# Scores masked, scaled and reduced in one VectorE pass; turned P of the MLA heads emptied by VectorE; low parts of the output weights at other places

**Profiler page.** The page is one execution under the profiler, slowest core; times in us unless marked ns, Lnnn a source line. Parts: engine busy times, 40 slices in busy tenths (PEclk is TensorE's granted clock), DMA queues, the critical chain, the costliest instruction groups (busy, mean ns, idle before and its releaser), DMA issues.

```text
span 1476.9 us, 17986 instructions
## 1 busy us (share of the span) xinstructions
PE 1427.5 (97%) x6705; PEld 1177.5 (80%) x6705; DVE 1177.6 (80%) x1003; ACT 959.4 (65%) x835; POOL 8.4 (1%) x49
## 2 busy tenths in 40 slices
PE   7899999999979899999999999999999999999998
PEld 6778788887757788888888888878888888888886
DVE  5984545446895799899898899879888988888986
ACT  5574533344564677777777777767776776777774
POOL 2000000000000000000000000000000000000000
PEclk9999999999999899999999999999999999999999
DMA  8404755375403599999999999989999999999993
GB/s 276 155 30 154 245 183 187 115 233 173 171 27 103 189 388 364 367 368 376 335 353 379 370 347 376 377 294 366 376 365 358 372 375 309 373 377 355 369 377 113
DMA packets 181604, 421.56 MB, mean 285 GB/s; under 512 B 9240, under 2 KB 12364, under 8 KB 181516
## 3 DMA queue, kind: packets, MB, share of 16 engines
q1 hardware_dynamic: 178460, 418.56, 79.1%
q0 software_dynamic: 560, 1.59, 0.4%
q10 hardware_dynamic: 2496, 0.23, 0.1%
HBM read 419.28 MB, written 1.06 MB: 285 GB/s over the span
## 4 chain that ended last, share of the span: by engine, by line
PE 83%; DVE 10%; ACT 3%; issue 3%; DMA 1%; ACTq 0%; DVEq 0%
PE ps L1672 25%; PE ps L1674 25%; PE ps L1673 25%; DVE w_lo L1027 2%; PE ps L2037 2%; DVE w_lo L1430 2%; ACT w_hi L641 1%; PE ps L2003 1%; DVE h L1559 1%; DVE work L1136 1%; PE ps L1772 1%; ACT w_hi L878 1%; PE ps L1779 0%; PE ps L2015 0%; PE ps L2014 0%
## 5 line engine op out<-in xcount | busy, mean ns | idle before, releaser
L1430 DVE TENSOR_TENSOR w_lo<-raw,w_hi 128x2048 fp32r<-128x2048 f32 x336 | 768.1, 2289 | 107.9 <-ACT w_hi L878 107.2
L878 ACT ACTIVATE w_hi<-raw 128x2048 fp32r<-128x2048 f32 x336 | 644.8, 1919 | 244.7 <-PE ps L1674 244.6
L1672 PE MATMUL ps<-w_hi,xT_hi 128*128 128x512 f32 (+2 forms) x1312 | 515.6, 393 | 14.8 <-issue 4.1
L1674 PE MATMUL ps<-w_hi,xT_lo 128*128 128x512 f32 (+2 forms) x1312 | 508.5, 388 | 0.0
L1673 PE MATMUL ps<-w_lo,xT_hi 128*128 128x512 f32 (+2 forms) x1312 | 507.4, 387 | 0.0
L1672 PEld LDWEIGHTS ps<-w_hi,xT_hi 128*128 128x128 f32 x1312 | 247.3, 189 | 67.9 <-issue 8.8
L1674 PEld LDWEIGHTS ps<-w_hi,xT_lo 128*128 128x128 f32 x1312 | 247.1, 188 | 51.0
L1673 PEld LDWEIGHTS ps<-w_lo,xT_hi 128*128 128x128 f32 x1312 | 247.6, 189 | 47.3
L1672 PE MATMUL ps<-w_hi,hT_hi 128*128 128x512 f32 (+1 forms) x548 | 214.7, 392 | 2.4 <-DVE hT_lo L1041 2.4
L1027 DVE TENSOR_TENSOR w_lo<-raw,w_hi 128x2048 fp32r<-128x2048 f32 (+4 forms) x65 | 138.3, 2137 | 98.1 <-ACT w_hi L641 97.9
L1674 PE MATMUL ps<-w_hi,hT_lo 128*128 128x512 f32 (+1 forms) x548 | 213.0, 389 | 0.0
(11 more groups left out here) (264 smaller groups left out, 717.0 us busy)
## 6 DMA issues: line engine op xcount, KB each, us to landing
raw<-in_od_ex_gate_dram SPq DMA_DIRECT2D x112, 1024.0 KB, 5.8
raw<-in_od_ex_up_dram SPq DMA_DIRECT2D x112, 1024.0 KB, 6.3
raw<-in_od_ex_down_dram SPq DMA_DIRECT2D x112, 1024.0 KB, 6.1
raw<-in_od_w_qkv_dram SPq DMA_DIRECT2D x12, 1024.0 KB, 5.2
raw<-in_ev_ff_gate_dram SPq DMA_DIRECT2D x10, 1024.0 KB, 5.2
raw<-in_ev_ff_up_dram SPq DMA_DIRECT2D x10, 1024.0 KB, 6.0
raw<-in_ev_ff_down_dram SPq DMA_DIRECT2D x10, 1024.0 KB, 5.0
raw<-in_ev_w_in_dram SPq DMA_DIRECT2D x5, 1024.0 KB, 8.8
```

What stands on the lines that cost most here:

```text
L878: act.activation(w_hi[:, (DENSE + q) % SPLIT, :], raw[:, r, :], ACT.Copy).then_inc(hi_ready, 1)
L1430: dve.tensor_tensor(w_lo[:, k, :], raw[:, raw_of(DENSE + q), :], w_hi[:, k, :].bitcast(F32), ALU.subtract).then_inc(lo_ready, 1)
L1672: pe.matmul(out, x_hi, hi, start=start, stop=False)
L1674: return pe.matmul(out, x_lo, hi, start=False, stop=stop)
```

**Starting point.**

| what | value |
|---|---|
| time, median of 3 runs | 1477.59 us (1477.2 to 1478.73) |
| the profiled execution's own time | 1479.04 us |
| span of its profile | 1476.9 us |
| PE busy | 1427.5 us (97%) |
| DVE busy | 1177.6 us (80%) |
| ACT busy | 959.4 us (65%) |
| chain that ended last | PE 83%, DVE 10%, ACT 3%, issue 3%, DMA 1% |
| mean granted clock of TensorE | 0.991 |

**Computes.**

```python
# layer 0, MLA heads (8) and band heads (8, with a relative bias)
s = (q_nope @ k_nope + q_rot @ k_rot) * scale          # MLA
s = q @ k * dh ** -0.5 + bias                          # band
p = softmax(where(mask, s, -inf)); out = p @ v
h = h + y @ ev_w_out; h = h + swiglu(rmsnorm(h))
# layer 1, differential attention (8 heads of 2 score maps)
s = q @ k * dh ** -0.5; p = softmax(where(mask, s, -inf))
a = p[:, :, 0] - lam * p[:, :, 1]; out = a @ v
o = rmsnorm(out, g_sub) * (1 - lam_init)
h = h + o @ od_w_out; h = h + moe_top2_of_8(rmsnorm(h))
```

**Patch.**

- The scores of a unit are taken from PSUM in two instructions, one for each query tile, which add mask or bias, multiply by the negated factor and keep the running minimum. The result in SBUF is the negated score and the minimum the negated maximum; ScalarE's exponential has a scale of -1. The two reductions and the semaphore `scores_read` between are gone; TensorE's wait for a free score bank is on `max_ready`. The band heads' bias is multiplied by the root of the head width beforehand.
- The turned P of the 8 MLA heads is emptied by VectorE, that of all others by ScalarE as before, with a semaphore of its own.
- In layer 1 the low parts of output units 1 and 2 were made at steps 8 and 9 of VectorE's loop; unit 1 is now made at step 4, unit 2 after the loop, between `low_y(1, 0)` and `output_norm(1)`.
- `keep_busy` in layer 1's loop issues 2 matmuls a step instead of 3.

```diff
@@ -359,12 +359,12 @@
         q_turned = sem("q_turned")
         k_turned = sem("k_turned")
         scores_psum = sem("scores_psum")
-        scores_read = sem("scores_read")
         max_ready = sem("max_ready")
         exp_done = sem("exp_done")
         diff_done = sem("diff_done")
         p_psum = sem("p_psum")
         p_turned = sem("p_turned")
+        p_turned_mla = sem("p_turned_mla")
         pv_done = sem("pv_done")
         outputs_ready = sem("outputs_ready")
         y_ready = sem("y_ready")
@@ -691,10 +691,11 @@
             def exponentials(u, unit, s, slot):
                 act.wait_ge(max_ready, unit + 1)
-                act.activation(s[:, slot, 0:P], s[:, slot, 0:P], ACT.Exp,
+                act.activation(s[:, slot, 0:P], s[:, slot, 0:P], ACT.Exp, scale=-1.0,
                                bias=negmax[:, u, 0:1], accum_out=psum_l[:, u, 0:1])
-                act.activation(s[:, slot, P:384], s[:, slot, P:384], ACT.Exp,
+                act.activation(s[:, slot, P:384], s[:, slot, P:384], ACT.Exp, scale=-1.0,
                                bias=negmax[:, u, 1:2], accum_out=psum_l[:, u, 1:2]).then_inc(exp_done, 1)
             def turn_p(head, pt):
@@ -778,7 +779,7 @@
                     split_to(out0 + i // 3)
                 if i < A_HEADS + B_HEADS:
                     exponentials(i, i, s0, i % S0)
-                if i >= TURN_LAG:
+                if i >= A_HEADS + TURN_LAG:
                     turn_p(i - TURN_LAG, pt0)
             turn_y(0, 0)
             turn_y(0, 1)
@@ -1132,13 +1133,17 @@
                 if slot_head is not None:
                     dve.wait_ge(p_psum, slot_head + 1)
-                for a, n, rows in added:
-                    ins = dve.scalar_tensor_tensor(out=s[:, slot, a:a + n], in0=ps[:, score_bank(unit % 16), a:a + n], scalar=factor,
-                                                   in1=rows, op0=ALU.mult, op1=ALU.add)
-                ins.then_inc(scores_read, 1)
-                dve.wait_ge(scores_read, unit + 1)
-                dve.tensor_reduce(negmax[:, u, 0:1], s[:, slot, 0:P], AX.X, ALU.max, negate=True)
-                dve.tensor_reduce(negmax[:, u, 1:2], s[:, slot, P:384], AX.X, ALU.max, negate=True).then_inc(max_ready, 1)
+                for t, (a, n) in enumerate(((0, P), (P, T))):
+                    ins = dve.tensor_tensor_reduce(out=s[:, slot, a:a + n], in0=ps[:, score_bank(unit % 16), a:a + n], in1=added[t],
+                                                   scale=-factor, scalar=3e38, op0=ALU.add, op1=ALU.min, accum_out=negmax[:, u, t:t + 1])
+                ins.then_inc(max_ready, 1)
+            def turn_p(head, pt):
+                dve.wait_ge(p_psum, head + 1)
+                if head >= 2:
+                    dve.wait_ge(pv_done, head - 1)
+                dve.tensor_copy(pt[:, head % 2, :], ps[:, 2 + head % 2, 0:384]).then_inc(p_turned_mla, 1)
             def low_y(layer, half):
@@ -1233,7 +1238,8 @@
             project("in", 0, u0, EVEN_IN, range(1, UP_AFTER))
             dve.wait_ge(bias_landed, 16 * B_HEADS)
             for head in range(B_HEADS):
-                dve.tensor_tensor(bias[:, head, :], reversed_keys(head, 0, T), mask[:, P:384], ALU.add)
+                dve.scalar_tensor_tensor(out=bias[:, head, :], in0=reversed_keys(head, 0, T), scalar=B_DH ** 0.5, in1=mask[:, P:384],
+                                         op0=ALU.mult, op1=ALU.add)
             dve.wait_ge(unit_used, AT["ukv", 0, 0] + 1)
             for t in range(TT):
                 for m in range(2):
@@ -1309,11 +1315,13 @@
                 if u in (6, 9, 12):
                     split_to(out0 + u // 3 - 1)
                 if u < A_HEADS:
-                    added, factor = [(0, 384, mask[:, :])], A_QK ** -0.5
+                    added, factor = (mask[:, 0:P], mask[:, P:384]), A_QK ** -0.5
                 else:
                     row = bias[:, u - A_HEADS, :]
-                    added, factor = [(0, P, row[:, P:T]), (P, T, row)], B_DH ** -0.5
+                    added, factor = (row[:, P:T], row), B_DH ** -0.5
                 scores(u, u, s0, u % S0, factor, added, u - S0 if u >= S0 else None)
+                if TURN_LAG <= u < A_HEADS + TURN_LAG:
+                    turn_p(u - TURN_LAG, pt0)
                 if u in (10, 14):
                     head_outputs(0, (u - 10) // 4)
             for g in (2, 3):
@@ -1394,10 +1402,10 @@
             for i in range(C_HEADS + DIFF_LAG):
                 if i < C_HEADS:
                     for m in range(2):
-                        scores(2 * i + m, 16 + 2 * i + m, s1, (2 * i + m) % S1, C_DH ** -0.5, [(0, 384, mask[:, :])],
+                        scores(2 * i + m, 16 + 2 * i + m, s1, (2 * i + m) % S1, C_DH ** -0.5, (mask[:, 0:P], mask[:, P:384]),
                                16 + i - S1 // 2 if i >= S1 // 2 else None)
-                if i >= C_HEADS - 1:
-                    split_to(AT["out1", 0, 0] + i - C_HEADS + 2)
+                if i == C_HEADS // 2:
+                    split_to(AT["out1", 0, 0] + 2)
                 if i >= DIFF_LAG:
                     difference(i - DIFF_LAG)
                 if i in (7, 9):
@@ -1418,6 +1426,7 @@
             for g in (2, 3):
                 head_outputs(1, g)
             low_y(1, 0)
+            split_to(AT["out1", 0, 0] + 3)
             output_norm(1)
             low_y(1, 1)
             split_to(DENSE)
@@ -1760,7 +1769,7 @@
             def scores(unit, q, k):
                 if unit % 16 >= len(SCORE_BANKS):
-                    pe.wait_ge(scores_read, unit - len(SCORE_BANKS) + 1)
+                    pe.wait_ge(max_ready, unit - len(SCORE_BANKS) + 1)
                 b = score_bank(unit % 16)
                 pe.matmul(ps[:, b, 0:P], q(0), k(P), start=True, stop=True)
                 pe.matmul(ps[:, b, P:384], q(1), k(T), start=True, stop=True).then_inc(scores_psum, 1)
@@ -1771,10 +1780,18 @@
                 for n in range(count):
                     pe.matmul(ps[:, 7, :], xT_hi[:, n, 0:P], xT_hi[:, 0:2, :].rearrange("p c n -> p (c n)"), start=True, stop=True)
+            def wait_turned(head):
+                if head < A_HEADS:
+                    pe.wait_ge(p_turned_mla, head + 1)
+                else:
+                    pe.wait_ge(p_turned, head - A_HEADS + 1)
             def turn_p(head, ready, count, s, slot):
                 pe.wait_ge(ready, count)
                 if head >= 2:
-                    pe.wait_ge(p_turned, head - 1)
+                    wait_turned(head - 2)
                 for n in range(3):
                     ins = pe.transpose(ps[:, 2 + head % 2, n * P:(n + 1) * P], s[:, slot, n * P:(n + 1) * P], ident[:, :])
                 ins.then_inc(p_psum, 1)
@@ -1784,7 +1801,7 @@
                 head = 16 * layer + n
                 bank, at = output_bank(layer, n)
                 per = 2 if layer else 4
-                pe.wait_ge(p_turned, head + 1)
+                wait_turned(head)
                 if n % per == 0 and n >= 2 * per:
                     pe.wait_ge(outputs_ready, 4 * layer + n // per - 1)
@@ -1968,7 +1985,7 @@
                 if TURN_LAG <= i < C_HEADS + TURN_LAG:
                     n = i - TURN_LAG
                     turn_p(16 + n, diff_done, n + 1, s1, 2 * n % S1)
-                keep_busy(3)
+                keep_busy(2)
                 if i >= VALUE_LAG:
                     n = i - VALUE_LAG
                     weigh_values(1, n, pt1, lambda t: u1[:, t, 2 * C_MIX + n * P:2 * C_MIX + (n + 1) * P], 2 * C_DH)
```

**Forecast.** TensorE was taken to bound the expert and dense parts and layer 0's loop, VectorE layer 1's loop. Gains of 0.5 + 3.5 + 2.2 = 6.2 us gave 1471.4 us, 8 times in 10 between 1466.5 and 1476.5.

**Effect.** New time over old: 0.9919, so faster.

| | before | changed |
|---|---|---|
| time, median | 1478.16 us (1477.2 to 1479.11, 4 runs) | 1466.08 us (1464.9 to 1467.73, 4 runs) |
| ratio, 95% interval | | 0.9919 (0.9902 to 0.9936) |
| span of the profile | 1476.9 us | 1462.8 us |
| PE / DVE / ACT busy | 1427.5 / 1177.6 / 959.4 us | 1420.9 / 1164.8 / 955.5 us |
| mean granted clock | 0.991 | 0.994 |

The kernel is 12.1 us faster, about twice the 6.2 us of the forecast and just under its range.

What follows compares the result with a forecast made beforehand.

Steps and rivals of the forecast that it cites:

- VectorE is the limit in layer 1's loop, TensorE in layer 0's: Both score loops: VectorE busy 21.91 of 24 us in layer 1, TensorE all 30 us of layer 0's steady stretch.
- 0.5 had been predicted: Start of layer 0's loop, where TensorE first waits for exponentials: a gain of about 0.5 us.
- VectorE saves 0.3 to 0.5 us per unit: Layer 1's loop: both reductions go, reading the minimum costs 0.2 to 0.4 us; 5 to 8 us over 16 units.
- TensorE takes over as the limit before all of it is seen, I count 3.5 us: Layer 1's loop: of VectorE's 5 to 8 us only 3.5 us show, even with a third of the fillers gone.
- What follows only starts earlier: Everything behind layer 1's loop: it only starts earlier, with no term of its own in the 6.2 us sum.
- The low parts (2.2 us predicted): End of layer 1's loop: two low parts of 2.20 us leave the chain, about 2.2 us come back, 2.2 gained.
- the way to lose: Layer 1's loop and output projection: fewer fillers prolong the slow clock, some 10 us more TensorE work; slower given 0.09.
- left alone: Expert and dense parts: held by TensorE and untouched by the change, so no gain was counted there.

**Why the gain was twice as large as predicted.**

**Main cause.** The one-pass scores are the main cause. With them alone the kernel took 1466.13 us (ratio to the kernel before 0.9927, 0.9901 to 0.9953), the changed kernel 1466.08 (0.9919, 0.9902 to 0.9936). VectorE set the period of a step in layer 1's loop; a score unit took 1.11 us of it before and 0.56 us after. From the first score to the last weighed values the loop fell from 37.8 to 30.8 us by the pass alone, and to 29.0 us with the whole change, where the prediction had 3.5 us for the pass and 2.2 for the low parts.

**"VectorE is the limit in layer 1's loop, TensorE in layer 0's" was right.** In layer 0 TensorE is busy for 30.00 of 30 us after as before; the loop there lost 1.2 us in its filling part, 0.7 with the pass alone, where 0.5 had been predicted. With ScalarE emptying the turned P again the loop was 0.5 us longer, so that part of the change is worth half a microsecond in the loop.

**"VectorE saves 0.3 to 0.5 us per unit" was too low.** It saves 1.11 - 0.56 = 0.55 us, 8.8 us on 16 units. The estimate charged 0.2 to 0.4 us per unit for reading the minimum out, figures that came from no row. The reads take 83 ns each but start with the next pass, so they add nothing to the period. The Trainium skill says on the page "VectorE: DVE Perf Modes", section "Two Vector instructions with no wait between them", that an operation which also writes out its accumulator is two instructions; the trace agrees, with 64 such reads of 81 to 88 ns.

**"TensorE takes over as the limit before all of it is seen, I count 3.5 us" is the step that failed.** With the pass alone 7.0 of the 8.8 us arrived. The order of limits was right for some of the steps only. In steps 0 and 1 TensorE does set the distance, 1.8 us instead of 2.2. From step 2 to step 5, before values are weighed, VectorE remains the limit: 2.24 to 2.27 us a step instead of some 3.35, as in the trace with the pass alone (two steps that follow each other; the second unit of each lies between):

```profile
415.68 0.28 DVE L1135 CUSTOM_DVE_ANT_0 work<-ps,mask 128x128 f32<-128x128 f32 x1
...
417.95 0.29 DVE L1135 CUSTOM_DVE_ANT_0 work<-ps,mask 128x128 f32<-128x128 f32 x1
```

In the later ones TensorE does become the limit, at 2.7 to 2.9 us a step. This is a limit with three of the matmuls that nobody reads (fillers, `keep_busy`) a step, and the third counts: with it put back into the changed kernel the loop was 1.8 us longer and the time 1469.39 instead of 1466.08 us. How 3.5 us were counted the prediction doesn't say. The number is close to the 24 - 20.55 = 3.45 us in which TensorE was idle in the window that it quotes, and that busy time was measured at a clock of 0.86. It shrinks when the clock rises. Over the whole loop, before and with the pass alone (us, busy us of PE, PEld, DVE, ACT and POOL, granted clock, DMA share, GB/s):

```profile
409.79:447.63 37.84, 29.53 (x174) 21.70 (x175) 33.77 (x87) 22.50 (x77) 0.00 (x0) 0.91 0.18 56
...
408.97:439.85 30.88, 25.95 (x175) 19.18 (x175) 25.73 (x103) 21.40 (x77) 0.00 (x0) 1.00 0.22 69
```

The same matmuls keep TensorE busy for 29.53 us at a clock of 0.91 and for 25.95 us at 1.00. The clock did not make the old loop long by itself: its steps took some 3.35 us also where the clock was 1.00, and one step of 3.93 us stands in its slow stretch.

**"What follows only starts earlier" failed too.** It put what lies behind the loop at nothing. From the last weighed values to the experts' first gather the profiled executions took 39.3 us before and 36.9 changed, and a part of the experts 1.3 us less; the two paragraphs on the clock and on the experts' part tell what is known of it.

**The low parts (2.2 us predicted) were sized right in the loop and are not settled in the time.** Moved alone they shortened the loop by 2.1 us; moved back in the changed kernel they lengthened it by 2.3 us. But moved alone the time was 1478.19 against 1478.63 us (ratio 0.9993, 0.9981 to 1.0006), and moved back 1467.44 against 1466.08 with overlapping ranges. The medians do not add up: the pass alone equals the whole change, though it has a loop 1.8 us longer. In the two profiled executions they nearly do: from layer 1's first score to the end the pass alone took 1.7 us longer than the changed kernel, and its first score of layer 1 came 1.1 us earlier, mostly because the changed kernel's execution had a slow stretch ahead of layer 0's scores that its edits don't explain. The two differ in the loop's clock as well: the low part at step 4 stops TensorE for 2.57 us, and behind that stop the changed kernel's clock fell, while the pass alone kept 1.00 through the loop:

```profile
420.00:425.00 5.00, 2.43 (x19) 1.75 (x17) 4.86 (x17) 2.80 (x13) 0.00 (x0) 0.96 0.35 90
425.00:430.00 5.00, 5.00 (x30) 3.73 (x30) 2.86 (x15) 3.25 (x14) 0.00 (x0) 0.70 0.33 125
```

These are windows of the changed kernel: TensorE busy 2.43 of 5 us, then a clock of 0.70.

**The clock came out on the other side, in part.** The prediction had it as the way to lose: fewer fillers, a longer slow stretch, about 1481 us. Instead, from the last weighed values to the experts' first gather it took 39.3 us in the profiled execution before, 36.6 with the pass alone and 36.9 changed; the clock was 0.72 in 450 to 455 us and 0.63 in the router's part before, and 1.00 and 0.80 in these places changed. The router's part, before and changed:

```profile
477.00:487.00 10.00, 6.95 (x45) 6.76 (x43) 5.92 (x27) 6.36 (x9) 0.00 (x0) 0.63 0.01 2
...
467.00:476.00 9.00, 5.96 (x45) 5.77 (x44) 6.03 (x27) 6.56 (x9) 0.00 (x0) 0.80 0.01 2
```

In the first 26 us of the layer-1 loop the old kernel's clock was 0.87, in the first 25 us of that of the pass alone 1.00. The Trainium skill, page "TensorE: Matmul & The Clock Gate", Part 1, says that activity releases the throttle. The trace agrees only roughly: with more fillers at the end of the old loop the dip behind it was gone, but the changed kernel with three fillers, whose TensorE was busy throughout 435 to 440 us at the end of its loop, had one too (0.66). So it is not shown which wait a dip follows from, and it differs between executions: 26 timed runs of the old kernel have a mean clock of 0.988 to 0.994, and the time falls as it rises, from 1480.6 to 1483.1 us at 0.988 to 1475.6 to 1476.9 us at 0.994. The runs with the pass alone have 0.994 to 0.996. Some 2.5 us of the 12 are therefore put down to the clock by the trace, and no run has isolated them. The timed runs bound it: at the same mean clock of 0.993 the old kernel took 1475.4 and 1476.8 us and the changed one 1465.3 and 1466.8, so some 10 of the 12 us are there at an equal clock.

**In the experts' part 1.3 to 1.6 us more were gained by something not predicted and not explained.** The prediction had this part as left alone. From its first turned tile to its last gather it took 711.1 to 712.5 us in the kernels with the old scores, and 709.5 to 709.8 in those with the new. The old ones have one long wait there. Waits of TensorE in that part, kernel before:

```profile
PE ps L2037 <- DVE h L1559: 2.8, 7, 0.7
PE ps L1672 <- DVE w_lo L1430: 2.4, 1, 2.4
```

and changed (us in total, times, longest):

```profile
PE ps L2054 <- DVE h L1568: 2.8, 7, 0.7
PE ps L1681 <- issue: 0.9, 1, 0.9
```

In the kernel before VectorE began a low part there at 979.70 us, 3.6 us after its high part was ready (974.17 + 1.91 = 976.08 us):

```profile
974.17 1.91 ACT L878 ACTIVATE w_hi<-raw 128x2048 fp32r<-128x2048 f32 x1
...
979.70 2.29 DVE L1430 TENSOR_TENSOR w_lo<-raw,w_hi 128x2048 fp32r<-128x2048 f32 x1 [4.27 <-ACT w_hi L878]
```

Such a wait of VectorE, put down to ScalarE with 4.3 or 4.4 us, is in all three programs with the old passes; in the five with the new none is over 2.0 us. The programs differ in VectorE's instructions ahead of that loop; which property of them matters was not tried. The very end (16.4 instead of 17.9 us) isn't the change: it was 17.5, 17.7 and 17.8 us in three other runs with the new pass.

**What to carry to other kernels.**

Where an engine's own instructions set the period of a loop, merge its passes first, and price the merged pass by the distance of starts, not by the sum of the durations in the groups. Ask which engine limits each part of the loop, filling and steady steps apart, before cutting a gain by the next engine's busy share. Small parts that each shorten a loop by some 2 us need not add up in the time: read them in their own stretch of the trace, and look at the granted clock before a difference behind the loop is explained. Where timed runs differ in their mean clock, compare those with the same one.

**What the runs showed of the hardware.**

- VectorE's add, scale and running minimum in one instruction took 288 and 420 ns on 128 x 128 and 128 x 256 elements; the pass without the minimum took 289 and 414 ns on the same shapes (band heads of the kernel before). The minimum costs next to nothing, and its read-out of 83 ns runs beside the next pass.
- The clock of TensorE at the start of layer 1's output projection was 1.00 in four of the eight programs profiled and 0.66 to 0.77 in windows of 5 us in the other four (one profile each), behind the same wait of 1.83 us; what decides it was not found.
- In one place of the experts' loop VectorE began an instruction 3.6 us after its input was ready; three programs have a wait of that kind, five others don't. Unexplained.
